# Entering the block-product groups of a two-layer decoder step: token sums in two steps from x, two plain column pairs

### Which function is being tuned?

```python
def rms_norm(x, g):
    xf = x.astype(jnp.float32)
    y = xf * lax.rsqrt(jnp.mean(xf * xf, axis=-1, keepdims=True) + RMS_EPS)
    return (y * g.astype(jnp.float32)).astype(x.dtype)

def half_ffn(x, g, w_gate, w_up, w_down):
    h = rms_norm(x, g)
    return x + 0.5 * ((jax.nn.silu(h @ w_gate) * (h @ w_up)) @ w_down)
...
    for layer in range(DEPTH):
...
        xp = half_ffn(xp, norm_g[layer, 0], *ffn_a)
...
        xp = xp + yp
...
        xp = half_ffn(xp, norm_g[layer, 2], *ffn_b)
...
    y_prompt = rms_norm(xp, final_norm_g)
```

### What was edited?

- The first feed-forward computes two column pairs plainly (`EARLY` 4) in place of one, and its first call has two groups fewer; the banks turn by one accordingly.
- Token sums come in two steps: at the even chunk of a pair the first sum, at the odd chunk the others. Only the second token half of x is scaled by ScalarE (`scale_half`); the first half is scaled inside VectorE's operation. High and low parts of the sums follow each step.
- ScalarE's squares and VectorE's additions of them come behind the scaling and the sums of the chunk.
- At the last chunk ahead of a call, the low part of a weight block is made behind the chunk's own work, not ahead of it. The weight sums of a call's first group are made one unit earlier.
- The norm factor of the later feed-forwards comes behind the weights' high parts of the next group.
- The first down unit of a second part waits for its last pair's low part inside the unit.

```diff
--- before.py
+++ after.py
@@ -57,7 +57,7 @@
 DOWN_IN = ([*range(12)], [12, 13, *range(8)])
 DOWN_U = 2
 DOWN_UNITS = KC * DOWN_U
-EARLY = 2
+EARLY = 4
 AB_UNITS = 22
 C_CQ, C_CKV, C_KPE, C_F, C_Q, C_I, C_G = 0, 3, 5, 6, 10, 14, 18
 UQ_UNITS, UKV_UNITS = 3, 2
@@ -78,7 +78,7 @@
 
 def turn(g):
 
-    return (g + 2) % 3
+    return (g + 1) % 3
 
 
 class Call:
@@ -89,7 +89,7 @@
 
     def __init__(self, no, part, g0):
         self.no, self.part, self.g0 = no, part, g0
-        self.pairs = range(1 if no == 0 else 0, SPLIT) if part == 0 else range(SPLIT, FPAIRS)
+        self.pairs = range(EARLY // 2 if no == 0 else 0, SPLIT) if part == 0 else range(SPLIT, FPAIRS)
         self.end = g0 + 2 * len(self.pairs)
         self.n = U0[f"down{no}{'ab'[part]}"]
         self.groups = G0[f"down{no}{'ab'[part]}"]
@@ -227,7 +227,7 @@
         a_hi, = tiles_at(R(16), ("a_hi", [P, A_SLOTS, NT], F32R))
         a_lo, = tiles_at(R(30), ("a_lo", [P, A_SLOTS, NT], F32R))
         b12_hi, b12_lo = tiles_at(R(24), ("b12_hi", [P, KC // 2, HALF], F32R), ("b12_lo", [P, KC // 2, HALF], F32R))
-        xg, sums = tiles_at(R(38), ("xg", [P, 2, NT]), ("sums", [P, 3, HALF]))
+        xg, sums = tiles_at(R(38), ("xg", [P, 2, HALF]), ("sums", [P, 3, HALF]))
         w_sum, = tiles_at(R(54), ("w_sum", [P, 16, P]))
         w_raw0, w_raw1, p6 = tiles_at(R(58), ("w_raw0", [P, 16, P]), ("w_raw1", [P, 16, P]), ("p6", [P, HALF]))
         w_raw = [w_raw0, w_raw1]
@@ -486,7 +486,7 @@
 
 
         def chunk_act(res, d, dd, split=True, hfs=(0, 1)):
-
+            sums = split and res not in PLAIN
             for hf in hfs:
                 n = 16 * res + 2 * dd + hf + 1
                 if res:
@@ -495,81 +495,94 @@
                 scale = gain[:, bass.ds(G_NORM + 8 * res + dd, 1)]
                 if split and res in PLAIN:
                     nc.scalar.activation(h_hi[:, dd, half[hf]], src, ACT.Copy, scale=scale).then_inc(S("h_hi_done"), 1)
-                elif split and dd % 2:
+                    square(res, d, dd, hf)
+                elif sums and dd % 2:
                     nc.scalar.activation(b2_hi[:, dd // 2, half[hf]], src, ACT.Copy, scale=scale).then_inc(S("h_hi_done"), 1)
-                elif split and hf == 0:
+                elif sums and hf == 0:
                     nc.scalar.activation(b11_hi[:, dd // 2, :], src, ACT.Copy, scale=scale).then_inc(S("h_hi_done"), 1)
-                if split and res not in PLAIN:
-                    scaled_x(res, dd, half[hf])
-                to = acc if isinstance(d, int) and d == 0 else t2
-                if not res and d >= 2:
-                    nc.scalar.wait_ge(S("squares_added"), 2 * (d - 2) + hf + 1)
-                nc.scalar.activation(to[:, half[hf]], src, ACT.Square).then_inc(S("squared"), 1)
-            if split and res not in PLAIN and dd % 2:
-                round_sums(res, dd // 2)
-
-        def scaled_x(res, dd, cols):
+                elif not split:
+                    square(res, d, dd, hf)
+            if sums:
+                scale_half(res, dd)
+                for hf in hfs:
+                    square(res, d, dd, hf)
+                round_sums(res, dd)
+
+        def square(res, d, dd, hf):
+            to = acc if isinstance(d, int) and d == 0 else t2
+            if not res and d >= 2:
+                nc.scalar.wait_ge(S("squares_added"), 2 * (d - 2) + hf + 1)
+            nc.scalar.activation(to[:, half[hf]], x[:, dd, half[hf]], ACT.Square).then_inc(S("squared"), 1)
+
+        def scale_half(res, dd):
 
             n = 4 * SUMS_NO[res] + dd // 2
             if n:
-                nc.scalar.wait_ge(S("sums_made"), 5 * n - 1)
-            nc.scalar.activation(xg[:, dd % 2, cols], x[:, dd, cols], ACT.Copy, scale=gain[:, G_NORM + 8 * res + dd:G_NORM + 8 * res + dd + 1]) \
+                nc.scalar.wait_ge(S("sums_made"), 6 * (n - 1) + 4)
+            nc.scalar.activation(xg[:, dd % 2, :], x[:, dd, half[1]], ACT.Copy, scale=gain[:, G_NORM + 8 * res + dd:G_NORM + 8 * res + dd + 1]) \
                 .then_inc(S("x_scaled"), 1)
 
-        def round_sums(res, i):
-            n = 4 * SUMS_NO[res] + i
-            nc.scalar.wait_ge(S("sums_made"), 5 * n + 4)
-            nc.scalar.activation(sum_hi[:, i, :, :], sums[:], ACT.Copy).then_inc(S("x_scaled"), 1)
-
-        def token_sums(res, i):
-
-            n = 4 * SUMS_NO[res] + i
-            nc.vector.wait_ge(S("x_scaled"), sums_rounded(res, i) - 1)
-            if n:
-                nc.vector.wait_ge(S("sums_made"), 5 * n)
-            one, two = (slice(0, HALF), slice(HALF, NT))
-            nc.vector.tensor_tensor(sums[:, 0, :], xg[:, 0, one], xg[:, 0, two], ALU.subtract).then_inc(S("sums_made"), 1)
-            nc.vector.tensor_tensor(sums[:, 2, :], xg[:, 0, two], xg[:, 1, two], ALU.subtract).then_inc(S("sums_made"), 1)
-            nc.vector.wait_ge(S("sums_made"), 5 * n + 1)
-            nc.vector.tensor_tensor(sums[:, 1, :], sums[:, 0, :], xg[:, 1, two], ALU.add).then_inc(S("sums_made"), 1)
-            nc.vector.wait_ge(S("sums_made"), 5 * n + 3)
-            nc.vector.tensor_tensor(sum4[:, i, :], xg[:, 1, one], sums[:, 1, :], ALU.subtract).then_inc(S("sums_made"), 1)
-
-        def sums_rounded(res, i):
-
-            return 3 * (i + 1) if res == 0 else 12 + 20 * (SUMS_NO[res] - 1) + 5 * (i + 1)
-
-        def sums_rest(res, i):
-            n = 4 * SUMS_NO[res] + i
-            nc.vector.wait_ge(S("x_scaled"), sums_rounded(res, i))
-            nc.vector.tensor_tensor(sum_lo[:, i, :, :], sums[:], sum_hi[:, i, :, :], ALU.subtract).then_inc(S("sums_made"), 1)
+        def round_sums(res, dd):
+            n, i, which = 4 * SUMS_NO[res] + dd // 2, dd // 2, SUMS_OF[dd % 2]
+            nc.scalar.wait_ge(S("sums_made"), 6 * n + (4 if dd % 2 else 1))
+            nc.scalar.activation(sum_hi[:, i, which, :], sums[:, which, :], ACT.Copy).then_inc(S("x_scaled"), 1)
+
+        SUMS_OF = (slice(0, 1), slice(1, 3))
+
+        def token_sums(res, dd):
+
+            n, i = 4 * SUMS_NO[res] + dd // 2, dd // 2
+            own = x[:, dd, half[0]]
+            scale = gain[:, G_NORM + 8 * res + dd:G_NORM + 8 * res + dd + 1]
+            nc.vector.wait_ge(S("x_scaled"), 4 * n + 1 + 2 * (dd % 2))
+            if dd % 2 == 0:
+                if n:
+                    nc.vector.wait_ge(S("sums_made"), 6 * n)
+                nc.vector.scalar_tensor_tensor(sums[:, 0, :], own, scale, xg[:, 0, :], op0=ALU.mult, op1=ALU.subtract).then_inc(S("sums_made"), 1)
+                return
+            nc.vector.wait_ge(S("sums_made"), 6 * n + 2)
+            nc.vector.tensor_tensor(sums[:, 1, :], sums[:, 0, :], xg[:, 1, :], ALU.add).then_inc(S("sums_made"), 1)
+            nc.vector.tensor_tensor(sums[:, 2, :], xg[:, 0, :], xg[:, 1, :], ALU.subtract).then_inc(S("sums_made"), 1)
+            nc.vector.wait_ge(S("sums_made"), 6 * n + 3)
+            nc.vector.scalar_tensor_tensor(sum4[:, i, :], own, scale, sums[:, 1, :], op0=ALU.mult, op1=ALU.subtract).then_inc(S("sums_made"), 1)
+
+        def sums_rest(res, dd):
+            n, i, which = 4 * SUMS_NO[res] + dd // 2, dd // 2, SUMS_OF[dd % 2]
+            nc.vector.wait_ge(S("x_scaled"), 4 * n + 2 + 2 * (dd % 2))
+            nc.vector.tensor_tensor(sum_lo[:, i, which, :], sums[:, which, :], sum_hi[:, i, which, :], ALU.subtract).then_inc(S("sums_made"), 1)
 
         def b_count(res, dd, hf):
 
             return PIECES[res] + 3 * (dd // 2) + dd % 2 + hf + 1
 
         def chunk_dve(res, d, dd, split=True, hfs=(0, 1)):
+            sums = split and res not in PLAIN
+            scale = gain[:, bass.ds(G_NORM + 8 * res + dd, 1)]
             for hf in hfs:
-                n = 16 * res + 2 * dd + hf + 1
-                scale = gain[:, bass.ds(G_NORM + 8 * res + dd, 1)]
                 if split and res in PLAIN:
                     nc.vector.wait_ge(S("h_hi_done"), PIECES[res] + 2 * dd + hf + 1)
                     nc.vector.scalar_tensor_tensor(h_lo[:, dd, half[hf]], x[:, dd, half[hf]], scale,
                                                    h_hi[:, dd, half[hf]], op0=ALU.mult, op1=ALU.subtract) \
                         .then_inc(S("h_lo_done"), 1)
-                elif split and (dd % 2 or hf == 0):
+                    add_square(res, d, dd, hf)
+                elif sums and (dd % 2 or hf == 0):
                     hi, lo = (t[:, dd // 2, half[hf]] for t in (b2_hi, b2_lo)) if dd % 2 else (t[:, dd // 2, :] for t in (b11_hi, b11_lo))
                     nc.vector.wait_ge(S("h_hi_done"), b_count(res, dd, hf))
                     nc.vector.scalar_tensor_tensor(lo, x[:, dd, half[hf]], scale, hi, op0=ALU.mult, op1=ALU.subtract) \
                         .then_inc(S("h_lo_done"), 1)
-                if hf == 1 and split and res not in PLAIN and dd % 2:
-                    token_sums(res, dd // 2)
-                nc.vector.wait_ge(S("squared"), n)
-                if not (isinstance(d, int) and d == 0):
```

(60 more changed lines are left out.)

### What did one profiled run look like?

The page is one execution under the profiler, slowest core; times in us unless marked ns, Lnnn a source line. Parts: engine busy times, 40 slices in busy tenths (PEclk is TensorE's granted clock), DMA queues, the critical chain, the costliest instruction groups (busy, mean ns, idle before and its releaser), DMA issues.

```text
span 2218.2 us, 41927 instructions
## 1 busy us (share of the span) xinstructions
PE 2088.6 (94%) x16909; PEld 1954.3 (88%) x16909; DVE 1506.5 (68%) x2529; ACT 929.8 (42%) x1471; POOL 122.1 (6%) x230
## 2 busy tenths in 40 slices
PE   6999999999776788999999999999999999999997
PEld 6999999998444446899999989999999998999997
DVE  7894686467654244898559689848766678984875
ACT  7452344354221334655335455424442245541443
POOL 0000000001134332000000000000000000000000
PEclk8999999999987889999999999999999999999999
DMA  3232223234799893232223322232232221233222
GB/s 138 96 107 86 93 97 104 92 127 123 203 269 278 239 243 125 72 100 96 96 96 104 113 70 96 99 121 70 98 101 95 95 96 67 96 103 117 77 91 81
DMA packets 105721, 258.86 MB, mean 117 GB/s; under 512 B 14897, under 2 KB 49730, under 8 KB 105474
## 3 DMA queue, kind: packets, MB, share of 16 engines
q1 hardware_dynamic: 94354, 224.63, 32.0%
q0 software_dynamic: 11184, 31.69, 4.9%
HBM read 251.10 MB, written 5.16 MB: 116 GB/s over the span
## 4 chain that ended last, share of the span: by engine, by line
PE 84%; DVE 6%; ACT 4%; DMA 2%; issue 2%; SPq 1%; POOLq 0%; DVEq 0%; ACTq 0%; POOL 0%
PE bank L436 12%; PE bank L438 12%; PE bank L437 12%; PE bank L1918 11%; PE bank L1919 11%; PE bank L1920 11%; PE bank L1957 7%; DMA sb_s_raw<-in_cache 2%; PE bank L2111 2%; SPq L679 1%; PE bank L2126 1%; DVE sb_s_ring L1653 1%; PE bank L2210 1%; PE bank L2338 1%; DVE sb_w_lo L373 0%
## 5 line engine op out<-in xcount | busy, mean ns | idle before, releaser
L436 PE MATMUL bank<-sb_a_hi,sb_w_hi 128*128 128x260 f32 x1408 | 400.5, 284 | 2.8 <-DVE sb_a_lo L1296 2.8
L438 PE MATMUL bank<-sb_a_hi,sb_w_lo 128*128 128x260 f32 x1408 | 398.4, 283 | 0.0
L437 PE MATMUL bank<-sb_a_lo,sb_w_hi 128*128 128x260 f32 x1408 | 397.3, 282 | 0.0
L342 ACT ACTIVATE sb_w_hi<-sb_raw 128x1024 fp32r<-128x1024 f32 (+2 forms) x199 | 176.7, 888 | 494.8 <-PE bank L438 474.7
L1918 PE MATMUL bank<-sb_b_hi,sb_w_hi 128*128 128x260 f32 x1032 | 309.0, 299 | 8.7 <-DVE sb_b_lo L563 5.4
L1918 PE MATMUL bank<-sb_sum_hi,sb_w_hi 128*128 128x260 f32 x1032 | 296.3, 287 | 15.2 <-DVE sb_sum_lo L545 12.6
L349 DVE TENSOR_TENSOR sb_w_lo<-sb_raw,sb_w_hi 128x1024 fp32r<-128x1024 f32 (+2 forms) x199 | 200.5, 1007 | 152.8 <-ACT sb_w_hi L342 148.3
L1919 PE MATMUL bank<-sb_sum_lo,sb_w_hi 128*128 128x260 f32 x1032 | 294.7, 286 | 0.0
L1920 PE MATMUL bank<-sb_sum_hi,sb_w_lo 128*128 128x260 f32 x1032 | 294.2, 285 | 0.0
L1919 PE MATMUL bank<-sb_b_lo,sb_w_hi 128*128 128x260 f32 x1032 | 293.4, 284 | 0.0
L1920 PE MATMUL bank<-sb_b_hi,sb_w_lo 128*128 128x260 f32 x1032 | 292.2, 283 | 0.0
(11 more groups left out here) (343 smaller groups left out, 4246.9 us busy)
## 6 DMA issues: line engine op xcount, KB each, us to landing
sb_w_raw<-in_w_group SPq DMA_DIRECT2D x172, 512.0 KB, 4.3
sb_s_raw<-in_cache SPq DMA_DIRECT2D x256, 144.0 KB, 4.3
sb_raw<-in_w SPq DMA_DIRECT2D x71, 512.0 KB, 3.3
sb_raw<-in_w SPq DMA_DIRECT2D x64, 384.0 KB, 3.0
sb_v_raw<-in_cache POOLq DMA_DIRECT2D x192, 128.0 KB, 5.0
sb_raw<-in_w SPq DMA_DIRECT2D x64, 320.0 KB, 2.9
sb_v_raw<-in_cache SPq DMA_DIRECT2D x64, 128.0 KB, 5.4
sb_x<-in_x SPq DMA_DIRECT2D x4, 520.0 KB, 7.2
```

What stands on the lines that cost most here:

```text
L342: nc.scalar.activation(w_hi[slot][:, 0:w, :], raw[slot][:, 0:w, :], ACT.Copy).then_inc(S("w_hi_done"), 1)
L436: nc.tensor.matmul(out, wh, xh, start=first and t == 0, stop=False)
L437: nc.tensor.matmul(out, wh, xl, start=False, stop=False)
L438: mm = nc.tensor.matmul(out, wl, xh, start=False, stop=last and t == len(chunks) - 1)
```

### How fast was the old version?

| | |
|---|---|
| time, median of 3 | 2218.87 us (2210.31 to 2221.53) |
| the profiled execution: time, span | 2219.88 us, 2218.2 us |
| TensorE matmul busy | 2088.6 us (94%) |
| VectorE busy | 1506.5 us (68%) |
| ScalarE busy | 929.8 us (42%) |
| TensorE clock granted, mean | 0.967 of full |
| chain that ended last | PE 84%, DVE 6%, ACT 4%, DMA 2%, issue 2% |

### What was expected?

TensorE was taken to bound the kernel, with 84% of the chain that ended last. Gains of 10.6 us at the start and 2.5 us at three later entries gave 2218.9 - 13 = 2206 us, range 2198 to 2215.

### Faster or slower?

Change in run time: -1.0%.

The changed kernel takes 2190.57 us (median of 6 runs, 2187.78 to 2197.53) against 2212.41 us for the kernel before (6 runs, 2210.31 to 2221.53). The ratio is 0.9896, 95% interval 0.9879 to 0.9913: about 22 us faster, where 13 were forecast. The profiled execution of the changed kernel took 2191.89 us (span 2190.1 us).

The account below looks back on a forecast made before the run.

Parts of the forecast that it names:

- the term for the three later entries into a call: Three later entries into a block-product call: earlier sums less a longer kept-product wait, net 0.8 us each, 2.5 us in all.
- The start: First feed-forward's first group: 15.3 us recovered, less 2.2 us for extra units and 2.5 us kept, gain 10.6 us.
- the wait that stays: Behind the last plain unit at the start: 1.5 us of TensorE wait kept, VectorE still having about 5.5 us of work.
- the last sum comes 1.9 us earlier: At the three later entries: moving weight low part, squares and half the scaling behind the sums brings the last sum 1.9 us earlier.
- the late norm factor: At the three later entries: norm factor behind the weights ends later, so the 0.9 us kept-product wait grows by about 1.1 us.
- more where the clock now holds: At the three later entries: a gain above the net 0.8 us each where the clock no longer falls, given no size.

### Why was the prediction wrong: one place right, one undersized, one not seen?

The direction was right and the size was not: about 13 us were forecast, 2206 us, and 22 were measured, from 2212.41 to 2190.57 us, outside the range of 2198 to 2215 us. Two steps failed: the term for the three later entries into a call was too small (2.5 us forecast, 5.3 us measured at full clock, and more where the clock had fallen before), and the moved wait at the second down parts had no term (3.7 us measured). **The main cause of the gain is the second plain column pair at the start: the token sums are made while TensorE works on it, and no longer while it waits.** Done alone, it took the kernel from 2214.08 to 2202.45 us, about half of the whole gain, and shortened the stretch from the first unit to the first down unit by 13.3 us. Between 38 and 60 us TensorE in the kernel before waited for low parts of the sums and for the drain of the last unit (us in total, times, longest):

```profile
PE bank L1918 <- DVE sb_sum_lo L545: 5.6, 2, 3.0
PE bank L1918 <- DVE sb_t L1260: 3.4, 1, 3.4
```

and a lowered clock around them, as in this stretch (length, TensorE's busy time and matmuls, granted clock, DMA):

```profile
50.00:54.00 4.00, 1.02 (x3) 0.50 0.00 0
```

With the second pair alone there was no wait from 38 to 75 us, and the clock stayed at 1.00.

*The start: right.* The forecast was 15.3 us recovered in the first group, less 2.2 us for four units in place of two groups, less 2.5 us of waits and clock that stay: 10.6 us. The changed kernel is 10.6 us shorter there (168.55 to 157.96 us from the first unit to the first down unit). The terms did not all hold, so that the exact match is in part luck: the wait that stays is 1.4 us where 1.5 were kept, the clock stayed at 1.00 where 1 us was kept for it, and the plain units took about 0.9 us more than reckoned. The wait is for the last low part of the sums. It comes from VectorE's order behind the last plain unit, which its timeline in the changed kernel shows (start, duration, line, operation):

```profile
60.75 0.43 DVE L1280 TENSOR_TENSOR sb_t<-bank,sb_t 128x260 f32<-128x260 f32 x1 [1.15 <-PE bank L438]
61.84 1.23 DVE L373 TENSOR_TENSOR sb_w_lo<-sb_w_sum,sb_w_hi 128x1024 fp32r<-128x1024 f32 x1 [0.67 <-ACT sb_w_hi L369]
62.99 0.42 DVE L552 TENSOR_TENSOR sb_sum_lo<-sb_sums,sb_sum_hi 128x260 fp32r<-128x260 f32 x1
63.51 0.43 DVE L544 TENSOR_TENSOR sb_sums<-sb_sums,sb_xg 128x260 f32<-128x260 f32 x1
...
65.28 0.69 DVE L552 TENSOR_TENSOR sb_sum_lo<-sb_sums,sb_sum_hi 128x520 fp32r<-128x520 f32 x1
```

The second step of the last pair's sums stands behind the drain of the last unit, so it can't run under that unit's matmuls. With the sums of a pair made in one go ahead of that drain (the two pairs alone) this wait was gone and the stage was 2.7 us shorter still. Of this 1.6 us lie in the groups (103.8 against 105.4 us from the first group to the first down unit); the rest lies in the plain units, whose first two took 13.9 to 15.1 us in the eight profiles. At the start, then, the new order of the sums costs about 1.6 us.

*The three other entries: the mechanism right, the size wrong.* These are the entries into feed-forwards 2, 3 and 4, called second, third and last here. The forecast was that the last sum comes 1.9 us earlier, that the late norm factor takes back 1.1 us, and that 2.5 us remain over three entries. Measured against a kernel with two plain pairs, the new down wait and the old entries, the three calls are 5.3 us shorter with the clock held in both (457.93 to 452.60 us); against the profiled execution of before they are 9.9 us shorter. Three terms make the difference.

First, what VectorE has ahead of the sums. At the second entry the kernel before had this, from x complete to the last low part:

```profile
924.20 1.22 DVE L373 TENSOR_TENSOR sb_w_lo<-sb_w_sum,sb_w_hi 128x1024 fp32r<-128x1024 f32 x1
925.34 0.48 DVE L563 SCALAR_TENSOR_TENSOR sb_b_lo<-sb_x,sb_gain,sb_b_hi 128x260 fp32r<-128x260 f32 x1
...
927.95 0.42 DVE L569 TENSOR_TENSOR sb_acc<-sb_acc,sb_t 128x260 f32<-128x260 f32 x1
928.96 0.97 DVE L545 TENSOR_TENSOR sb_sum_lo<-sb_sums,sb_sum_hi 128x780 fp32r<-128x780 f32 x1 [0.58 <-ACT sb_sum_hi L522]
```

and the changed kernel has this:

```profile
908.80 0.89 DVE L571 SCALAR_TENSOR_TENSOR sb_b_lo<-sb_x,sb_gain,sb_b_hi 128x260 fp32r<-128x260 f32 x2 [0.25 <-ACT sb_b_hi L500]
...
910.70 0.76 DVE L584 TENSOR_TENSOR sb_acc<-sb_acc,sb_t 128x260 f32<-128x260 f32 x2
911.38 0.69 DVE L552 TENSOR_TENSOR sb_sum_lo<-sb_sums,sb_sum_hi 128x520 fp32r<-128x520 f32 x1
911.99 1.22 DVE L373 TENSOR_TENSOR sb_w_lo<-sb_w_sum,sb_w_hi 128x1024 fp32r<-128x1024 f32 x1
```

From the end of x's addition to the last low part it was 5.7 us and is 3.5 us: 2.1 us earlier, so the 1.9 us of the forecast held. What it left out is when x itself is complete. With the old order that was 3.6 us behind the call's first matmul at the second and the last entry, and it is 2.4 us behind now; at the third it was 2.0 and is 2.7 us. So the waits for the chunk's low parts and the sums at the second entry sum to 4.6 us with the old order at full clock (0.35, 1.86 and 2.41 us) and to 1.6 us in the changed kernel (0.50 and 1.07 us), 3.0 us saved; at the last entry it is 3.0 us too, at the third 1.5 us (3.4 to 1.9 us).

Putting parts back priced them over the three calls. With all squares and their additions put ahead of the sums, the two waits grew by 3.8 us. With the weight's low part put ahead of the chunk's own work the calls were 2.1 us longer. With both and the norm factor put back, what stays (the sums in two steps, half of the scaling, the earlier weight sums) was still 1.8 us better than the old entries. The squares have the largest price, and the forecast did not price them by themselves: their additions now stand where VectorE would else wait for ScalarE to round the sums. With them ahead, VectorE stood idle there for 0.49 and 0.30 us in the last two chunks of the second entry, besides the 0.8 us of their own in each. But the kernel before had one of the last chunk's two additions behind the sums already (927.95 above), so against that kernel the squares are likely worth less and what stays more; the two together made 5.6 us (3.8 and 1.8), and their shares against the kernel before were not measured.

Second, the clock. In the profiled execution of before, the granted clock fell behind these waits at all three entries; one such stretch, behind the sums' wait at the second:

```profile
932.00:936.00 4.00, 4.00 (x26) 0.75 0.00 0
```

In the changed kernel the same place reads

```profile
909.00:913.00 4.00, 2.58 (x17) 1.00 0.00 0
913.00:917.00 4.00, 4.00 (x33) 1.00 0.02 4
```

The fall was forecast as something that might go away ("more where the clock now holds") with no price. The same code at the entries, in two other kernels, took 460.74 us with the clock falling at two entries and 457.93 us with it held, so a fall costs about 1.4 us a time; the profiled execution of before took 462.46 us. What this is worth on average in the timed runs was not measured. The Trainium skill, in "TensorE: Matmul & The Clock Gate", section "What's actually happening", says of the clock's rise at a kernel's start that its point differs from run to run for the same kernel. These profiles show something like it for a fall: two kernels with the same code at the last entry and the same waits of 1.86 and 2.41 us took 154.73 us there with a fall and 153.15 us without.

Third, the late norm factor takes back 0.8 to 1.1 us an entry, close to the 1.1 us forecast: with the factor put back ahead the calls were 2.7 us shorter in all. ScalarE's timeline at the second entry of the changed kernel shows why:

```profile
919.06 1.28 ACT L465 ACT_TABLE_LOAD   x1
920.35 0.85 ACT L465 ACTIVATE sb_r<-bank,sb_cst 128x260 f32<-128x260 f32 x2
921.21 1.28 ACT L470 ACT_TABLE_LOAD   x1
922.51 0.73 ACT L470 ACTIVATE sb_r<-sb_r 128x260 f32<-128x260 f32 x2
...
923.53 1.28 ACT L905 ACT_TABLE_LOAD   x1
...
926.75 0.37 ACT L920 ACTIVATE sb_p<-bank 128x260 f32<-128x260 f32 x1
```

Two table loads, logarithm and exponential take 4.1 us, a third load brings the silu table back, and the copy of the product that TensorE waits for comes behind all of them.

*The down parts: not seen.* The diff also moves a wait at the second down parts from the unit's start to where the pair is read. The prediction gave it no term. With this edit added to the two plain pairs each of the four parts became 0.93 to 0.94 us shorter, 3.7 us in all, and the median 3.1 us lower. The page before had it: idle time of 2.8 us, over four waits for the low part of the pair, at the first matmul of the down products.

*Two smaller places not seen.* The projections into the first mixer are 0.6 us shorter (132.7 to 132.1 us), and so are those into the convolution (139.9 to 139.3 us). Both are 0.6 us longer again with the weight's low part put back ahead: the same order at the last chunk, in front of a plain projection.

The sum at full clock is 10.6 + 5.3 + 3.7 + 1.2 = 20.8 us by the stages of the profiles. The falls of the clock at the entries that no longer come, up to 4.5 us in the profiled execution of before, lie around the rest of the 22 us; how they split in the timed runs stays open.

### What carries over to other kernels?

Where TensorE enters a stage that needs values made late, list in order what the slower engines do between the last input and that value, and price each item that could stand behind it; the items that nobody waits for soon (squares, a weight block read only 48 matmuls into the call) are the gain. List too what holds up that last input itself: here this gave as much as 1.2 us an entry. Go through every moved wait in a diff, also those of a few tenths of a us, and multiply by how often it comes. Work that is moved back lands in front of something else: the norm factor moved behind the weights held up the copy that the second group needs.

### What did the runs show of the hardware?

A switch of ScalarE's table cost no more than its load here: 1.28 us, and the next activation started 0.01 to 0.02 us behind it (919.06, 920.35, 921.21 and 922.51 us above). The Trainium skill, in "ScalarE: Activation LUTs", section "What ACT_TABLE_LOAD costs", gives the same load of about 1283 ns and adds a drain of about 1380 ns for every switch; for these switches the trace shows no such drain, and the measurement decides.

The clock can also fall behind one short wait that follows others: in the one profile with the squares ahead, it fell to means of 0.61 and 0.57 over 4 us right behind a wait of 1.82 us in the second group at two of three entries. In the changed kernel, with the same 1.82 us there and shorter waits ahead (0.5 to 0.8 and 1.07 us in place of 1.5 and 1.5 us), it fell at none.
